# The place of each matmul input's first slice in memory, and the slices that v's coefficients use

### Which function is being tuned?

```python
def one_chunk(xt):                      # _peer, for 128 tokens
    q = (xt @ w_q).reshape(BLOCK, PEER_HEADS, PEER_QDIM)
    ...                                 # top 16 of 16384 experts by keys1, keys2
    g = jax.nn.softmax(ts, axis=-1)
    act = jax.nn.gelu(jnp.einsum('chkd,cd->chk', u[idx], xt))
    coef = (g * act.astype(jnp.float32)).astype(xt.dtype)
    return jnp.einsum('chk,chkd->cd', coef, v[idx])

def swiglu_ffn(h, w_gate_up, w_down):   # four of them in the second block
    gate, up = jnp.split(h @ w_gate_up, 2, axis=-1)
    return (jax.nn.silu(gate) * up) @ w_down
```

### What does the change do?

The gap between slice 0 and slice 1 shrinks from 32 columns to 8. The skip ahead of each such tensor grows by 24 columns (96 bytes), or the one behind it shrinks by as many, so that slice 0 starts at 32 in place of 192 modulo 256 bytes, while the other slices and the operands behind the tensors keep their place. Block b of v's coefficients goes to slice 1 + b % 7 in place of b % 8, and waits for block b - 7 in place of b - 8.

```diff
     def at(self, k, n=256):
-        o = self.step * k + (32 if k else 0) + self.tokens
+        o = self.step * k + (8 if k else 0) + self.tokens
         return slice(o - n, o)
...
-        sb(ctx, "skip0", [128, 16])
+        sb(ctx, "skip0", [128, 40])
         XB = Input(sb(ctx, "XB", [128, 2, 2112], F32R))
-        sb(ctx, "skip1", [128, 112])
+        sb(ctx, "skip1", [128, 88])
...
-        sb(p1, "skip3", [128, 16])
+        sb(p1, "skip3", [128, 40])
         XA1 = Input(sb(p1, "XA1", [128, 2, 2624], F32R), 272, 320)
...
-        sb(p1, "skip4", [128, 48])
+        sb(p1, "skip4", [128, 24])
...
-        sb(p3, "skip6", [128, 32])
+        sb(p3, "skip6", [128, 56])
         XA = Input(sb(p3, "XA3", [128, 2, 2112], F32R))
...
-        sb(p3, "skip7", [128, 48])
+        sb(p3, "skip7", [128, 24])
...
-            return XB.both(b % 8)
+            return XB.both(1 + b % 7)
...
-                q.wait_ge(*(at("group", 63) if b < 2 else at("u", 7, 127) if b < 10 else at("v", b - 8, 7)))
+                q.wait_ge(*(at("group", 63) if b < 2 else at("u", 7, 127) if b < 9 else at("v", b - 7, 7)))
```

More of the change, by code:

```diff
@@ L252, in build @@
         pq = ExitStack()
-        sb(pq, "skip2", [128, 32])
+        sb(pq, "skip2", [128, 56])
         XQ = Input(sb(pq, "XQ", [128, 2, 2112], F32R))
         pq.close()
-        sb(p1, "skip3", [128, 16])
+        sb(p1, "skip3", [128, 40])
         XA1 = Input(sb(p1, "XA1", [128, 2, 2624], F32R), 272, 320)
@@ L293, in build @@
         pr.close()
-        sb(p1, "skip5", [128, 16])
+        sb(p1, "skip5", [128, 40])
         OA = Input(sb(p1, "OA", [128, 2, 2112], F32R))
@@ L371, in build @@
         slope = sb(p3, "slope", [128, 8, 128], BF16)
-        sb(p3, "skip9", [128, 32])
+        sb(p3, "skip9", [128, 56])
         hid = ExitStack()
@@ L378, in build @@
         uf = [sb(cs, "uf%d" % i, [128, 512]) for i in range(2)]
-        sb(cs, "skip10", [128, 32])
+        sb(cs, "skip10", [128, 8])
         uh, ul = ([sb(cs, "%s%d" % (n, i), [128, 512], F32R) for i in range(2)] for n in ("uh", "ul"))
```

### Where does the old version spend its time?

How to read it: one execution, slowest core, us unless ns; L and a number is a source line. 1 busy time by engine, 2 the same in 40 slices (tenths; PEclk the granted TensorE clock), 3 DMA queues, 4 the chain that set the end, 5 groups by cost and what they waited for, 6 DMA issues and landing times.

```text
span 2140.9 us, 41500 instructions
## 1 busy us (share of the span) xinstructions
PE 2095.9 (98%) x17394; PEld 2051.9 (96%) x17394; DVE 1421.1 (66%) x2427; ACT 1153.3 (54%) x1950; POOL 451.2 (21%) x393
## 2 busy tenths in 40 slices
PE   8989999999999999999999999999999999989998
PEld 8988899999999999999999999899999999989998
DVE  6885466999877875555567655757656664747654
ACT  5764355544777765454556545445545544545443
POOL 2251120113888830000002002311002001112001
PEclk9999999999999999999999999989999999999999
DMA  6433244454444345555556454324554555433553
GB/s 235 170 126 116 99 169 170 169 186 165 151 145 151 139 166 191 196 197 193 187 192 230 167 197 165 131 99 169 188 196 173 183 189 186 159 117 141 195 197 118
DMA packets 53017, 359.34 MB, mean 168 GB/s; under 512 B 5920, under 2 KB 8512, under 8 KB 10208
## 3 DMA queue, kind: packets, MB, share of 16 engines
q1 hardware_dynamic: 52400, 356.04, 46.4%
q10 hardware_dynamic: 432, 0.64, 0.1%
HBM read 355.61 MB, written 1.05 MB: 167 GB/s over the span
## 4 chain that ended last, share of the span: by engine, by line
PE 90%; DVE 7%; ACT 2%; issue 1%; DMA 0%; POOL 0%; SPq 0%; ACTq 0%; DVEq 0%; POOLq 0%
PE ps L570 90%; DVE wlo L1223 3%; DVE oh L1481 1%; ACT whi L1882 1%; DVE csel L1485 1%; DMA raw<-in_w_dram 0%; DVE XC L1294 0%; DVE thT L1353 0%; DVE thT L1349 0%; DVE cT L1291 0%; PE ps L739 0%; DVE hT L1667 0%; DVE cT L1289 0%; ACT L2086 0%; ACT sqT L1963 0%
## 5 line engine op out<-in xcount | busy, mean ns | idle before, releaser
L1223 DVE TENSOR_TENSOR wlo<-raw,whi 128x1024 fp32r<-128x1024 f32 x667 | 866.6, 1299 | 526.3 <-ACT whi L1882 524.1
L1882 ACT ACTIVATE whi<-raw 128x1024 fp32r<-128x1024 f32 x667 | 707.7, 1061 | 708.9 <-PE ps L570 706.6
L570 PE MATMUL ps<-XB,whi 128*128 128x256 f32 x5280 | 927.3, 280 | 5.5 <-DVE wlo L1223 3.2
L570 PEld LDWEIGHTS ps<-XB,whi 128*128 128x128 f32 x5280 | 799.7, 188 | 8.3 <-ACT coefA L2060 3.0
L570 PE MATMUL ps<-XB,wlo 128*128 128x256 f32 x2640 | 733.3, 278 | 0.0
L570 PE MATMUL ps<-XA,whi 128*128 128x256 f32 (+1 forms) x2992 | 533.5, 282 | 6.4 <-DVE wlo L1223 6.2
L570 PEld LDWEIGHTS ps<-XB,wlo 128*128 128x128 f32 x2640 | 498.1, 189 | 0.0
L570 PEld LDWEIGHTS ps<-XA,whi 128*128 128x128 f32 x2992 | 458.1, 189 | 12.0 <-issue 9.7
L570 PE MATMUL ps<-XA,wlo 128*128 128x256 f32 (+1 forms) x1496 | 418.2, 280 | 0.0
L570 PEld LDWEIGHTS ps<-XA,wlo 128*128 128x128 f32 x1496 | 284.4, 190 | 0.0
L2354 POOL TENSOR_TENSOR accA<-accA,sq 128x256 f32<-128x256 f32 x37 | 36.1, 977 | 1016.2 <-ACT sq L2150 664.4
(11 more groups left out here) (383 smaller groups left out, 2233.1 us busy)
## 6 DMA issues: line engine op xcount, KB each, us to landing
raw<-in_w_dram SPq DMA_DIRECT2D x332, 1024.0 KB, 4.8
raw<-in_w_dram SPq DMA_DIRECT2D x4, 512.0 KB, 7.3
xin<-in_xin_dram SPq DMA_DIRECT2D x4, 272.0 KB, 6.5
hT<-in_xin_dram SPq DMA_DIRECT2D x1, 1024.0 KB, 11.6
binb<-in_binb_dram SPq DMA_DIRECT2D x1, 1024.0 KB, 8.3
Fraw<-in_cst_dram SPq DMA_DIRECT2D x2, 384.0 KB, 4.9
out_dram<-hT ACTq DMA_DIRECT2D x2, 256.0 KB, 2.4
out_dram<-hT SPq DMA_DIRECT2D x1, 256.0 KB, 2.3
```

The lines of the kernel that those rows point to most:

```text
L570: return e.matmul(out, lhsT, rhs, start=start, stop=True, skip_group_check=True)
L1223: e.tensor_tensor(w_lo(u), w_raw(u), f32(w_hi(u)), ALU.subtract).then_inc(*sig("lo", u))
L1882: e.activation(w_hi(u), w_raw(u), AF.Copy).then_inc(*sig("hi", u))
```

### What were the times without the change?

| | |
|---|---|
| time, median of 3 runs | 2132.42 us (2128.6 to 2132.54) |
| the profiled execution: its own time | 2142.68 us |
| its span in the trace | 2140.9 us |
| granted TensorE clock, mean | 0.991 of full |
| TensorE matmul busy | 2095.9 us, 98%, 17394 matmuls |
| VectorE busy | 1421.1 us, 66% |
| ScalarE busy | 1153.3 us, 54% |
| GpSimd busy | 451.2 us, 21% |
| DMA | 359.34 MB, mean 168 GB/s |

### What happened to the run time?

Run time stayed within half a per cent, down by 0.43%.

The changed kernel takes 2121.03 us, the median of 9 runs (2118.7 to 2126.45), against 2131.99 us for 9 runs of the kernel before beside it: a ratio of 0.9957, with a 95% interval of 0.9943 to 0.9972. It is faster by 0.43%, about 9 us by the ratio.

What follows compares the result with a forecast made beforehand. TensorE, busy for 98% of the span, was taken to bound the kernel. From 2132.4 us, 1.7 us for v and three quarters of 8 us for first slices came off, giving 2125 us, range 2117 to 2136.

Steps and rivals of the forecast that it cites:

- TensorE sets the time, through the spacing of its matmuls: Whole kernel: TensorE is busy 98% of the span, matmuls back to back, so time is their spacing times their number.
- v without slice 0 saves 1.7 us: In v: a unit with coefficients in slice 0 costs about 0.11 us more; fifteen such units give 1.7 us.
- The shorter distance between a coefficient block and its reuse costs nothing: In v: a block waits for a tile one unit later, but is still six units old when asked for; no effect.
- First slices cost 0.02 us a tile more in a fast stretch: Outside v: 400 first-slice tiles at 0.02 us cost 8 us; three quarters of it was taken as saved at 32.
- Stretches that are slow anyway gain little: Outside v, as in forty tiles at 0.354 us whichever slice they read: about 70 first-slice tiles left out of the saving.
- The rival: Slow spacing is a state the old first slice ended; slow v costs 14 us, about 2144 us; chance of slower 0.20.

### Why was the prediction right in its number and wrong in its main step?

The forecast was 2125 us, from 2117 to 2136, faster by over 0.2% at even odds. The kernel took 2121.03 us, 0.43% less than before. The main cause is not the one that carried most of the sum: fewer matmuls ran at the slower of two spacings, 15% in place of 39% of those on the slices that did not move, while the first slices themselves became no cheaper. That a gain of 6 us put on the first slices was met by a gain elsewhere is luck.

- **TensorE sets the time, through the spacing of its matmuls.** Right. The other engines' busy time hardly moved, and the whole difference is in the start to start times of weight-tile matmuls and in the clock.
- **v without slice 0 saves 1.7 us.** Right. Those 360 matmuls give 1.6 us between the two traces, and with this part alone the kernel took 2129.83 us against 2131.18, 2.5 us less once both are brought to full clock.
- **The shorter distance between a coefficient block and its reuse costs nothing.** Right: v of the changed kernel holds 884 matmuls in 100 us, 882 being what the fast spacing gives.
- **First slices cost 0.02 us a tile more in a fast stretch, and may lose three quarters of that at 32, 6 of 8 us.** The cost is right, the saving is the step that failed. A first slice takes 118.0 ns a matmul at 192 and 117.8 at 32; 1193 such matmuls gave 0.2 us. At 128 it took 117.4. The sum also left out only about 70 tiles as slow anyway, where in the trace of before the stream came slow to slice 0 108 times, each with one to eight tiles on it.
- **Stretches that are slow anyway gain little.** Wrong, and here lies the main cause. The matmuls on the slices that did not move, all at 64, run at either 113.3 or 117.7 ns and keep to one for a long time; the two traces differ by 14.1 us on 13201 of them. Their slow share was 0.39 before and 0.15 after. The u product gives 6.3 of it; 5.8 are of the third feed-forward layer and largely the luck of the traced run, since with the slices of v alone changed that layer was mostly fast too. Where a slow stream came to slice 0 without a wait, at 192 it went on slow 99 times in 108, at 32 only 6 times in 19. Where it came fast to matmuls of another kind and then on to weight tiles again, it went on slow 62 times in 79 with 192 and 23 times in 122 with 32. About half of these are in the second half of u, where eight matmuls of 128 columns come ahead of each of 64 blocks and slice 0 right behind them: with 192 the spacing changed over at 63 of the 64, from slow to fast as well as from fast to slow, and with 32 the stream was fast ten matmuls later at 62. So the new place both ends the slow spacing sooner and lets it in less often.
- **The rival: the slow spacing is a state, and the old place brought TensorE out of it, so a slow v would cost 14 us.** The state is real, the direction was not: 32 ends it better than 192. What the rival feared came with all slices at 64: a median of 2147.55 us, and in the one traced run (2161.0 us) a v of 851 matmuls in 100 us and 136 slow passes of slice 0 of which none became fast. With the first slice of `XB` alone, the tensor that u and v read, back at 32, v was fast in the trace and the median 2123.01 us, against 2135.44 for the kernel before on that chip.

Over all runs the change is worth 7.0 us of span at full clock (2108.5 against 2115.5 us; the latter are the runs of the kernel before that went with the experiments, perhaps on another chip), less than the 14.1 us and v's 1.6 of the profiled pair, since the slow share varies from run to run. The new place of the first slices alone gives 5.4 of it, v without slice 0 alone 2.5. A smaller clock loss in the runs of the changed kernel (12.0 us, against 14.1) adds to the measured gain. That this is the change's doing is not shown: with first slices at 128 the kernel gained 4.4 us at full clock and lost 17.7 to the clock, and ended level with the kernel before, 2131.9 against 2131.18 us.

What stays open is why a matmul has two spacings. A weight load starts 3 ns after the matmul before it in both; its own matmul starts 110 ns after the load in the fast one and 114 to 115 ns in the slow one. The whole difference lies between a load and its matmul. That the two overlapping streams, weights and input, settle into either of two steady patterns, and that they meet at memory, are guesses. The Trainium skill (TensorE: Matmul & The Clock Gate, Step-by-step: what each phase is for) says that weights and the streaming input have SBUF read ports of their own, so that a load takes no bandwidth from a running matmul. No run here separates the two reads, but the addresses of the input do change the spacing.

### What carries over to other kernels?

In a long stream of alike matmuls read the spacing of starts over a stretch, or the number of matmuls in a window at full clock, and not the mean duration: two values a few per cent apart for the same shape mean a state, and the question is what enters and leaves it. A small irregularity that costs its own time, here one input slice in eight at another place, can pay for itself by breaking such a state; take it away and measure before calling it waste. One trace shows one draw of such a state, so look at a second before booking its saving. Bring runs to full clock (span by mean granted clock) before comparing variants within half a per cent.

### What did the runs show of the hardware?

- The same 256-column matmul with its weight load runs at 113.3 or 117.7 ns from start to start at full clock, and keeps either over whole stages: all 3072 matmuls of v, or the 528 of a down product. The Trainium skill (TensorE: Matmul & The Clock Gate, "Wait — 56ns, not 53.3ns?") gives the start to start time of back-to-back matmuls as the columns divided by 2.4 GHz and about 2.5 ns more, an estimate of 109.2 ns here; both measured values lie above it, and the measurement decides.
- The place of an input in its partition changes the spacing. Slices at 192, 32 and 128 modulo 256 bytes between slices at 64 cost 118.0, 117.8 and 117.4 ns a matmul. A whole unit at 192 in v ran at 117.8 ns and the next at 113.3, so the cost is the place's own and not only that of the step to it. All are multiples of 4 bytes, the element size, as the Trainium skill asks of a start address in fp32 (SBUF — State Buffer, Operand start alignment).
- Slice 0 right behind eight matmuls of 128 columns acts by its place. At 192 the spacing changed over at 63 of 64 such points; at 32 the stream was fast ten matmuls later at 62; at 128 it stayed slow at all 52 that it reached slow, and at 64 at all 63.
- The lower clock level took 12 to 18 us of a run on average, by kernel, with the mean clock between 0.990 and 0.996 in runs of the same kernel. That spread alone is worth 13 us, more than the change.
